# Experts of a routed transformer layer: four turned buffers moved to another place in SBUF

**Trace summary.** The page is one execution under the profiler, slowest core; times in us unless marked ns, Lnnn a source line. Parts: engine busy times, 40 slices in busy tenths (PEclk is TensorE's granted clock), DMA queues, the critical chain, the costliest instruction groups (busy, mean ns, idle before and its releaser), DMA issues.

```text
span 3642.8 us, 48743 instructions
## 1 busy us (share of the span) xinstructions
PE 3433.2 (94%) x17312; PEld 2755.1 (76%) x17312; DVE 2050.1 (56%) x2364; ACT 1499.9 (41%) x1836; POOL 867.1 (24%) x652
## 2 busy tenths in 40 slices
PE   4999779999999957999999999999999999999997
PEld 1888657777777736888888888888888888888885
DVE  2556466666666645555555555555555555555666
ACT  1222255555555512443343443443343433433442
POOL 2343124555555630000000000000000000000556
PEclk8999889999999978999999999999999999999999
DMA  7354532333333334566566566566566566566774
GB/s 244 121 177 150 189 106 84 100 94 96 98 100 93 96 118 139 185 207 208 182 208 199 176 209 202 184 207 207 185 207 197 180 209 198 184 207 203 248 271 144
DMA packets 340680, 620.61 MB, mean 170 GB/s; under 512 B 18276, under 2 KB 104324, under 8 KB 338564
## 3 DMA queue, kind: packets, MB, share of 16 engines
q1 hardware_dynamic: 313640, 569.69, 46.0%
q0 software_dynamic: 10080, 36.97, 4.4%
q10 hardware_dynamic: 16896, 13.11, 1.2%
HBM read 545.64 MB, written 74.09 MB: 170 GB/s over the span
## 4 chain that ended last, share of the span: by engine, by line
PE 57%; DVE 2%; POOL 1%; ACT 1%; issue 1%; DMA 0%; POOLq 0%; DVEq 0%; ACTq 0%
PE ps_a L1750 27%; PE ps_b L1750 27%; PE ps_et L1691 2%; DVE w_lo L1118 1%; POOL rstd L1447 0%; ACT w_hi L1115 0%; PE ps_i L1681 0%; DVE stats L1578 0%; DMA xg<-tok_scr,index 0%; POOL tile L1453 0%; DMA spare<-res_scr,index_near 0%; POOL tile L1451 0%; POOL spare L1451 0%; POOL spare L1453 0%; DVE y L1601 0%
## 5 line engine op out<-in xcount | busy, mean ns | idle before, releaser
L1118 DVE TENSOR_TENSOR w_lo<-raw,w_hi 128x2048 fp32r<-128x2048 f32 x384 | 896.7, 2335 | 971.1 <-ACT w_hi L1115 971.1
L1115 ACT ACTIVATE w_hi<-raw 128x2048 fp32r<-128x2048 f32 x384 | 735.6, 1916 | 1275.3 <-PE ps_a L1750 676.6
L1519 POOL DMA_INDIRECT res_scr<-y,index_out x30 | 67.0, 2233 | 1604.3 <-DVE y L1572 1484.8
L1750 PE MATMUL ps_b<-w_hi,xt_hi 128*128 128x512 f32 x1024 | 402.7, 393 | 0.0
L1750 PE MATMUL ps_a<-w_hi,xt_hi 128*128 128x512 f32 x1024 | 400.2, 391 | 0.0
L1750 PE MATMUL ps_b<-w_hi,xt_lo 128*128 128x512 f32 x1024 | 399.4, 390 | 0.0
L1750 PE MATMUL ps_b<-w_lo,xt_hi 128*128 128x512 f32 x1024 | 399.2, 390 | 0.0
L1750 PE MATMUL ps_a<-w_hi,xt_lo 128*128 128x512 f32 x1024 | 398.9, 390 | 0.0
L1750 PE MATMUL ps_a<-w_lo,xt_hi 128*128 128x512 f32 x1024 | 398.4, 389 | 0.0
L886 DVE TENSOR_TENSOR pt_lo<-ps_pt,pt_hi 128x512 fp32r<-128x512 f32 x320 | 219.2, 689 | 154.1 <-ACT pt_hi L788 152.1
L740 POOL TENSOR_SCALAR prob<-prob,inv 128x641 f32<-128x641 f32 x256 | 201.2, 808 | 345.4 <-DVE inv L879 345.4
(11 more groups left out here) (237 smaller groups left out, 6396.1 us busy)
## 6 DMA issues: line engine op xcount, KB each, us to landing
raw<-in_moe_w SPq DMA_DIRECT2D x192, 2048.0 KB, 7.9
k_in<-kt_scr SPq DMA_DIRECT2D x64, 384.0 KB, 4.2
ada_raw<-in_ada_w SPq DMA_DIRECT2D x16, 1024.0 KB
qt_scr<-qt_out SPq DMA_DIRECT2D x16, 1024.0 KB, 4.6
q_in<-qt_scr SPq DMA_DIRECT2D x64, 256.0 KB, 3.6
v_in<-v_scr SPq DMA_DIRECT2D x64, 192.0 KB, 3.7
ada_raw<-in_ada_w SPq DMA_DIRECT2D x4, 2048.0 KB, 17.4
x_in<-in_x SPq DMA_DIRECT2D x16, 512.0 KB, 5.7
```

Of the source, the lines that this page charges most:

```text
L1115: eng.activation(self.w_hi[b][:], src, ACT.Copy).then_inc(self.w_hi_done, 1)
L1118: eng.tensor_tensor(self.w_lo[b][:], src, self.w_hi[b][:].bitcast(F32), ALU.subtract).then_inc(self.w_lo_done, 1)
L1519: pool.indirect_dma_start(scratch["res"], bass.IndirectOffsetOnAxis(ap=index_out[s][:], axis=0), y[:, s, :], None, compute_op=ALU.add).the ...
L1750: last = pe.matmul(acc[:, s, :], x[:, k0 + k, rows], w[b][:, k, :], start=(first and k == 0 and i == 0), stop=(stop and k == KH - 1 and i ...
```

**Starting point.**

| | before |
|---|---|
| median of 3 runs | 3643.97 us |
| the profiled execution's own time | 3644.52 us |
| its span in the profile | 3642.8 us |
| TensorE (PE) busy | 3433.2 us, 94% of the span |
| VectorE (DVE) busy | 2050.1 us, 56% |
| ScalarE (ACT) busy | 1499.9 us, 41% |
| share of the chain that ended last: the matmuls into ps_a and ps_b at L1750 | 27% and 27% |
| first and last start of these matmuls | 1400.0 and 3620.3 us |

**Computes.**

```python
gate, idx = lax.top_k(jnp.swapaxes(aff, 1, 2), cap)          # cap = 256
xg = jax.vmap(lambda tb, ib: tb[ib])(t, idx)                  # 256 x 1024 per expert
hid = jax.nn.silu(jnp.einsum("becd,edf->becf", xg, w1)) * jnp.einsum("becd,edf->becf", xg, w3)   # 256 x 2048
y = jnp.einsum("becf,efd->becd", hid, w2) * gate[..., None].astype(t.dtype)                      # 256 x 1024
```

**Change tried.**

`xt_hi`, `xt_lo`, `ht_hi` and `ht_lo` are allocated right behind the weight buffers `raw`, `w_hi` and `w_lo`, ahead of the tables, and handed to `experts`. Their sizes, types and uses stay as they are. Before, they stood among the buffers of `experts`: `xt_hi` and `xt_lo` behind the tables and `xg`, and `ht_hi` and `ht_lo` behind `gate`, which has 8 bytes per partition, and two buffers of 4096 bytes. The buffers that stood behind the four, and the tables, lie at other addresses too. No instruction is added, removed or put in another order.

```diff
-def experts(nc, d, io, scratch, const, stream, slot_of, tables, out):
+def experts(nc, d, io, scratch, const, stream, turned_rows, slot_of, tables, out):
...
+    xt_hi, xt_lo, ht_hi, ht_lo = turned_rows
...
         xg = sb("xg", [P, NS, d.D + d.E])
-        xt_hi = sb("xt_hi", [P, d.KD, d.CAP], F32R)
-        xt_lo = sb("xt_lo", [P, d.KD, d.CAP], F32R)
         gate = sb("gate", [P, NS])
         act_out = sb("act_out", [P, NS, BANK])
         hid = sb("hid", [P, NS, BANK])
-        ht_hi = sb("ht_hi", [P, HF, d.CAP], F32R)
-        ht_lo = sb("ht_lo", [P, HF, d.CAP], F32R)
         y = sb("y", [P, NS, d.D])
...
             stream = ExpertWeights(nc, d, io, moe)
+
+            turned_rows = [moe.enter_context(nc.sbuf_tensor(name, [P, n, d.CAP], F32R)) for name, n in
+                           (("xt_hi", d.KD), ("xt_lo", d.KD), ("ht_hi", stream.HF), ("ht_lo", stream.HF))]
             tables = {"slots": moe.enter_context(nc.sbuf_tensor("slots", [P, d.CAP], F16)),
...
-            experts(nc, d, io, scratch, const, stream, aff, tables, out)
+            experts(nc, d, io, scratch, const, stream, turned_rows, aff, tables, out)
```

**Estimate beforehand.** The prediction took TensorE to bound the experts, busy 129.98 of 130 us. 3072 ht matmuls at 7.0 ns less give 21.5 us; 3644 less 21 gives 3623 us, range 3614 to 3637 us.

**Effect.** New time over old: 0.9965, so close to no change.

The kernel after the change takes 3631.47 us (median of 7 runs, 3629.69 to 3636.12), the kernel before it in the same comparison 3644.67 us (7 runs, 3643.18 to 3645.76). The ratio is 0.9965, with a 95% interval of 0.9954 to 0.9977: 13 us less.

The account below looks back on a forecast made before the run.

Parts of the forecast that it names:

- another small offset: Expert buffers: the 8 bytes of gate between xt_lo and ht_hi put ht at another small offset than xt, costing ht matmuls time.
- only the ht matmuls would change: Experts: 3072 matmuls on ht go from 233.5 to 226.5 ns; the 6144 on xt stay at 226.5 ns.
- the new common offset would be a fast one: Weights, xt and ht buffers share one offset after the change; chance 0.81 for faster by over 0.2%.
- one offset shared with the weights: Weight pieces, xt and ht buffers are all multiples of 256 bytes, so after the change all share one offset.
- The prediction's way to the slower side: Experts: 6144 xt matmuls go to 233.5 ns, ht ones stay; 43 us more, 3687 us; chance 0.07 for slower by over 0.2%.
- 3072 matmuls, each 7.0 ns less: Experts: six groups of 512 matmuls read the ht buffers, each costing 7.0 ns less, 21.5 us in all.
- all that a matmul costs there stands in the end time: Experts: TensorE busy 129.98 of 130 us, so one expert matmul's cost stands in the end time and nothing else there does.
- the conversions have slack: Experts: conversions have slack; VectorE and ScalarE are busy for 69.73 and 53.08 us of a 130 us stretch.

**Why the prediction was right, and where a term of it was too large.**

**The cause.** The prediction read from the rows that the same matmul costs 233.5 ns with the ht rows and 226.5 ns with the xt rows, put this down to the place of the stationary rows, in the form of another small offset, and forecast that only the ht matmuls would change, to 226.5 ns. So it came: they went to 226.5 ns, and the xt matmuls stayed there. That the new common offset would be a fast one was a guess with a chance put on it, and it held. The main cause of the 13 us is the offset of ht_hi and ht_lo against the weight buffers modulo 256 bytes, 32 before and 0 after. It was shown from both sides. With 224 bytes of gap put ahead of the ht buffers and 32 behind them, and nothing else changed, the kernel took 3632.2 us instead of 3645.9 us; with the buffers placed as the change does it, but a gap of 32 bytes between the xt and the ht buffers and one of 224 bytes behind ht, it took 3644.9 us, no different from before.

**Which offset.** The prediction spoke of one offset shared with the weights, and left open whether the offset by itself or the relation counts. The relation to the weights does: with the weights and all four buffers at 0 modulo 256, where the slow rows lay before, both groups ran at 226.5 ns and the kernel took 3629.7 us. With xt 64 bytes past the offset of the weights and ht 128 bytes past it, they ran at 233.5 and 232.5 ns and the kernel took 3675.8 us in its one run. The prediction's way to the slower side, the 6144 xt matmuls at the slow pace, had 43 us more than before; this is 30 us more. The 16 w1 and w3 phases took 2.3 us more each than before, 37 us, and the 16 w2 phases 6 us less in all, as the ht matmuls were a little faster than before and the waits in the last two experts shorter.

**Why the offset counts.** Between offsets of 0 and 32 bytes lie 6.7 ns of a step, 3%, with the instructions and the granted clock the same. The Trainium skill, "TensorE: Matmul & The Clock Gate", section "Step-by-step: what each phase is for", has the stationary load read SBUF through a port of its own, so that it "doesn't steal SBUF read bandwidth from the running matmul"; the Trainium skill, "SBUF — State Buffer", section "Who interferes with whom", lists the two read ports of TensorE as independent. Taken alone, that gives no reason why the address of the stationary rows should cost anything; the measurement shows a cost, and it decides. Whether the two reads meet somewhere, or something else compares the addresses, no run here shows.

**The size.** The forecast was 3623 us, 21 us less; measured were 3631.5 us, 13.2 us less (14.2 in the profiled executions). The term that was too large is "3072 matmuls, each 7.0 ns less", 21.5 us. The pace was right but for rounding (6.7 ns over 60 steps), it did not hold for all 3072, and not everything saved reached the end: the prediction took it that all that a matmul costs there stands in the end time. In the profiled executions:

| | us |
|---|---|
| forecast: 3072 x 7.0 ns | 21.5 |
| less: 7.0 ns is rounded up from 6.7 ns, 3072 x 0.3 | 0.9 |
| less: 24 of the 192 matmuls of an expert stand ahead of a wait for hid that was there before and grew, 16 x 0.15 | 2.4 |
| less: matmuls at a turn or behind it that did not reach 226.7 ns, 16 x 0.14 | 2.2 |
| plus: earlier start of the experts (0.3) and w1 and w3 phases shorter by 0.03 each | 0.8 |
| less: the last two experts, the rest of the sum; 1.3 of it is lower clock in the last one | 2.6 |
| measured | 14.2 |

The 0.15 and 0.14 us are read from middle experts and put down for all 16. The term of the wait could have been read before: the step to the turn of the last quarter of hid (TensorE transposes it there) was 0.42 us where others take 0.23, so TensorE already waited there for VectorE, and what is saved right ahead of a wait is lost in it. The busy share hides this wait, since the matmul ahead of it lasts 0.40 us in the profile. With that turn one weight piece later in both kernels, the w2 phase of an expert differed by 1.15 us instead of 1.00 us, and the one run of each took 3644.3 and 3625.5 us.

**The last expert.** There the final norm of the tiles takes VectorE's time, and TensorE waits 2 to 3 us for hid in both kernels. Behind this wait the kernel after got the lower clock for a while, which the kernel before did not. The busy times and the granted clock (the number ahead of the last two) of the stretch behind the wait, before and then after:

```profile
3579.00:3586.00 7.00, 6.95 (x34) 5.82 (x35) 4.21 (x5) 3.80 (x5) 6.03 (x2) 1.00 0.57 194
```

```profile
3563.00:3572.00 9.00, 8.45 (x35) 7.27 (x36) 6.01 (x9) 4.47 (x5) 7.45 (x5) 0.81 0.50 168
```

The timeline before, with the wait, up to the first matmul of the next piece:

```profile
3579.05 1.09 PE L1691 MATMUL ps_et<-ident,hid 128*128 128x128 f32 x8 [2.43 <-DVE hid L1631]
...
3585.59 0.40 PE L1750 MATMUL ps_a<-w_hi,ht_hi 128*128 128x512 f32 x1
```

And the timeline after:

```profile
3560.57 0.39 PE L1747 MATMUL ps_a<-w_hi,ht_lo 128*128 128x512 f32 x1
3563.55 1.97 PE L1688 MATMUL ps_et<-ident,hid 128*128 128x128 f32 x8 [2.59 <-DVE hid L1628]
3565.17 0.78 PE L1747 MATMUL ps_a<-w_hi,ht_hi 128*128 128x512 f32 x1
3565.74 0.63 PE L1747 MATMUL ps_a<-w_lo,ht_hi 128*128 128x512 f32 x1
...
3571.34 0.39 PE L1747 MATMUL ps_a<-w_hi,ht_hi 128*128 128x512 f32 x1
```

A granted clock of 0.81 over 9 us means that TensorE ran at 1.2 GHz for a part of them and at 2.4 GHz for the rest; before, the clock was 1.00. The turn took 1.97 us where it took 1.09 us before. From the start of the turn to the next piece it was 7.79 us, and 6.54 us before: 1.25 us more. This stands in the end time, as the chain of work that ended last runs through this turn and these matmuls in both kernels. The turn began 15.5 us earlier than in the kernel before (3579.05 and 3563.55 us), and the end came 14.2 us earlier, so this is the 1.3 us that went behind the turn.

That the change brings the lower clock is not shown. In the last expert the profiled executions with ht at the offset of the weights had it behind this wait (with the change, with the gaps of 224 and 32 bytes alone, and with all buffers at 0: 0.81 over 9 us each time), and the two with ht 32 bytes off did not (1.00 over 9 us); but one expert earlier the kernel before had it too, behind a wait of 2.39 us. TensorE waited 2.43 us in the last expert before and 2.59 us after, so the waits are much the same. Behind a later wait for w_lo the kernel after had the lower clock once more (0.66 from 3600 to 3605 us), and its last matmul started only 12.7 us earlier than before; this place is not on the chain that ended last, and the end did not move by it.

**The slack of the other engines.** The prediction let the conversions have slack. That held but for one place: TensorE waits for a converted weight piece once in the expert part, in the last expert, 1.15 us before and 2.02 us after. But the chain through VectorE's hid has no slack at the turn of the last quarter, and in the last two experts.

**What to carry to other kernels.**

When the same matmul has two paces with different operands, the distance between starts tells it and the busy share doesn't: compare the rows of one shape by tile, and where they differ, compare the addresses modulo 256 bytes of the stationary operand and of the moving one. A buffer of a few bytes among large ones shifts all that follow; allocate the operands that meet in one matmul back to back, with sizes that are multiples of 256 bytes. And ahead of multiplying a saving per instruction by their number, look in the stage for a step that already waits for another engine: what stands right ahead of it does not count.

**What the runs showed of the hardware.**

The start-to-start distance, read over 20 steps, of a 512-column fp32r matmul with a 128x128 stationary load ahead of each was 226.5 ns with the two operands' buffers at the same offset modulo 256 bytes, 233.5 ns at 32 and at 64 bytes apart, and 232.5 ns at 128 bytes apart, all at the full granted clock (over 60 steps 226.7 ns at the same offset and 233.3 ns at 32 bytes apart). The offset of both together did not matter (224 or 0), nor did a distance in memory of 71424 bytes against one of 49152. The duration of the stationary load in the rows, 188 ns, was the same in the kernels before and after, so the cost can't be seen there.
